# Experts' down units requested on ScalarE's DMA queue instead of SyncE's

## The chip, the cores and the metric

One Trainium2 chip, one of its cores. The metric is the device time of one execution in microseconds (us); lower is better. Engines: TensorE (PE), VectorE (DVE), ScalarE (ACT), GpSimd (POOL) and SyncE (SP). DMA transfers are requested by SyncE, ScalarE or GpSimd; each of the three has a queue of its own, and all share the core's 16 DMA engines.

## The reference

One step of an encoder layer over 1024 prompt tokens and 8 x 16 sample tokens (1152 rows of 1024). A mixer block (attention with forget gates, a recurrent branch, gates, output projection) is followed by a hierarchical mixture of experts: each token picks one of 4 groups, and 2 of the 8 experts in it. Only the experts matter here:

```
def expert_block(args):
    xblk, e = args
    return (jax.nn.silu(xblk @ w1[e]) * (xblk @ w3[e])) @ w2[e]
```

There are 32 experts. `w1` and `w3` are 1024 x 512 each, `w2` is 512 x 1024, all float32, so 6 MiB of weights are read for each expert, 192 MiB in all, whatever the routing. The products are computed at float32 accuracy.

## The kernel before

The last of the kernel's blocks (from line 2249) does the output projection, the routing, the experts and the final sum. The experts are a loop over `s` from 0 to 31, one expert a turn with up to 128 rows (further blocks of an expert with more rows run in a loop behind it).

**Units.** The weights of an expert come in six units of 1 MiB (128 partitions x 2048 floats): u0 and u1 are `w1` (gate), u2 and u3 `w3` (up), u4 and u5 `w2` (down). `place(u, s)` (line 419) gives each unit the place in SBUF that the same unit of the expert before had, and the count that the place's semaphore must have reached. Apart from the first and the last expert, u0 and u1 are in places 4 and 5 (tile `region3`), u2 and u3 in 0 and 1, u4 and u5 in 2 and 3 (tile `region1`). Each place is single: a unit goes through four steps there.

1. It is requested by `load_units` (line 2280) on SyncE's queue, once `e_mm{w}` says that TensorE is done with the unit of the expert before.
2. ScalarE copies it to its high half, `ew_hi` (`split`, line 2460), once it has landed.
3. VectorE subtracts that from the raw unit and writes the low half, `ew_lo`, over the raw one (`split` of VectorE, line 2755, shown under line 456).
4. TensorE multiplies with both halves, three matmuls for each of four slices: 12 a unit (lines 2989 to 2991 for u0 to u3, 3022 to 3024 for u4 and u5). The last one raises `e_mm{w}`.

**Orders.** All engines run a fixed order written out by hand. In turn `s`, TensorE does the gate and up units of `s` (`gate_up`), transposes the rows of `s + 1` (line 2979), does the down units of `s - 1` (`down`) and transposes the hidden values of `s` (line 3007). ScalarE does `put_h(s - 1)`, the splits of u4 and u5 of `s - 1`, `silu(s)`, the splits of u0 and u1 of `s + 1`, `put_x(s + 1)` (line 2468, the transposed rows), the split of u2, `put_y(s - 1, 0)` (line 2489, the first half of the result of `s - 1`), the split of u3 and `put_y(s - 1, 1)`. VectorE follows with the low halves in the same order; between those of u0 and u1 it does `gated(s)` (line 2774) and its part of `put_x(s + 1)`. GpSimd gathers the rows of `s + 2` (line 2352) and scatters the results of `s - 2` (line 2357).

SyncE's order in the loop is u0 to u3 of `s + 1`, then u4 and u5 of `s`, which is the order in which TensorE lets go of the places.

Of the kernel before, what the change touches and what calls it, by code (L numbers as in the profile page):

```python
# [13 lines left out]
P = 128  # L14
# [48 lines left out]
def trunk(nc, a, o):  # L63

    (y_p, y_s, k_p, v_p, lf_p, cv_p, h_p, k_s, v_s, lf_s, cv_s, h_s) = o
    with ExitStack() as ctx:
        sems = {}

        def sem(name):
            if name not in sems:  # L70
                sems[name] = nc.alloc_semaphore(name=name)
            return sems[name]
# [24 lines left out]
        def view(region, off, *dims):  # L97
            n = 1
            for d in dims:
                n *= d  # L100
            assert off + n <= region.shape[1], (off, n)
            v = region[:, off:off + n]
            if len(dims) == 2:
                v = v.rearrange("p (x y) -> p x y", x=dims[0])
            if len(dims) == 3:
                v = v.rearrange("p (x y z) -> p x y z", x=dims[0], y=dims[1])
            return v
# [53 lines left out]
        w1, w3, w2 = a["w1"][0], a["w3"][0], a["w2"][0]  # L161
# [9 lines left out]
        def spread(row, parts=P):  # L171

            return row.broadcast_to([parts, row.shape[-1]])

        def cut(rows_, like):

            return rows_ if len(like.shape) == 2 else rows_.rearrange("p (a n) -> p a n", a=like.shape[1])
# [231 lines left out]
        ew = [view(R, UNIT * k, 4, 512) for _, R, k in raw_at]  # L409
# [9 lines left out]
        def place(u, s):  # L419

            if not isinstance(s, int):
                return u, s
            if s == 0 and u < 4:
                return u, 0
            if s == NE - 1 and u >= 4:
                return u, NE - 1
            w = (u + 4) % NU
            return w, (s - 1 if w >= 4 else s + 1 if w in (2, 3) else s)
# [641 lines left out]
        for p in range(MOD_FROM, CH - 1):  # L1070
            u, w = 4 * (p - MOD_FROM), p * PER_PAIR + 4
            mod_at[w, "s"], mod_at[w, "b"] = (u, u + 1), (u + 2, u + 3)
        w = (CH - 1) * PER_PAIR
# [1175 lines left out]
        with nc.Block() as block:  # L2249


            @block.sync
            def _(e):

                def rows_in(j, at):
                    e.dma_start(xo[j], cut(xp[bass.ds(at, P), :], xo[j])).then_inc(sem(f"xo_in{j}"), 16)
                e.dma_start(N2, spread(a["norm2"])).then_inc(sem("n2_in"), 16)
                for j in range(2):
                    rows_in(j, j * P)
                for t in range(2, NT):  # L2260
                    j, n = t % 2, t // 2
                    e.wait_ge(sem(f"out_mm{j}"), n)
                    if t == 2 * NG // P:
                        e.wait_ge(sem("mix_st0"), G3 * CH // 2 * 16)
                        e.wait_ge(sem("mix_st_last"), 16)
                    e.dma_start(mt[j], mix_tile(t * P)).then_inc(sem(f"mt{j}"), 16)
                    e.wait_ge(sem(f"x1_made{j}"), n)
                    if t < LAST:
                        rows_in(j, t * P)
                    else:  # L2270
                        e.dma_start(xo[j], cut(xs, xo[j])).then_inc(sem(f"xo_in{j}"), 16)

                def unit_of(ex_id, u):

                    if u < 4:
                        w = (w1, w3)[u // 2][ex_id]
                        return w.rearrange("a (p c) f -> p (a c) f", p=P)[:, 4 * (u % 2):4 * (u % 2) + 4, :]
                    return w2[ex_id].rearrange("a (p c) (k n) -> p (a c k) n", p=P, n=512)[:, 4 * (u - 4):4 * (u - 3), :]

                def load_units(ex_id, s, units):  # L2280
                    for u in units:
                        w, n = place(u, s)
                        if not isinstance(n, int) or n:
                            e.wait_ge(sem(f"e_mm{w}"), n)
                        e.dma_start(ew[w], unit_of(ex_id, u)).then_inc(sem(f"eu_in{w}"), 16)
                e.wait_ge(sem("h2_made1"), PT_ // 2)
                load_units(slice(0, 1), 0, (0, 1))
                e.wait_ge(sem("out_mm0"), PT_ // 2 + 1)
                for b in range(DB):
                    e.dma_start(G2[1][b * DS:(b + 1) * DS], spread(mod_d[b + 1:b + 2, bass.ds(5 * D, D)], DS)).then_inc(sem("g2_in"), 16)  # L2290
                e.wait_ge(sem("h2_made0"), PT_ // 2 + 2)
                load_units(slice(0, 1), 0, (2, 3))
                e.dma_start(G2[0], spread(mod_d[0:1, bass.ds(5 * D, D)])).then_inc(sem("g2_in"), 16)
                e.wait_ge(sem("lg_mm1"), PT_ // 2)
                e.wait_ge(sem("lg_mm0"), PT_ // 2 + 1)
                e.dma_start(NF, spread(a["norm_f"].rearrange("(a d) -> a d", a=1))).then_inc(sem("g2_in"), 16)
                for s in range(NE):
                    if s + 1 < NE:
                        load_units(slice(s + 1, s + 2), s + 1, range(4))
                    load_units(slice(s, s + 1), s, (4, 5))  # L2300

                e.wait_ge(sem("meta"), 1)
                more = e.value_load(meta[0:1, MORE:MORE + 1], min_val=0, max_val=MORE - 1)
                with e.Fori(0, MORE) as i:
                    with e.If(i < more):
                        ex_id = e.value_load(meta[0:1, bass.ds(i, 1)], min_val=0, max_val=NE - 1)
                        load_units(bass.ds(ex_id, 1), i + NE, range(NU))

                e.wait_ge(sem("y_out0"), 16 * (NE // 2))
                e.wait_ge(sem("y_out1"), 16 * (NE // 2 - 1))  # L2310
                e.wait_ge(sem("yx_out"), (more + 1) * 16)

                for t in range(NT):
                    for k in range(2):
                        e.dma_start(y01[k][t], y2_d[k * TOK + t * P:k * TOK + (t + 1) * P, :]).then_inc(sem(f"y{k}_in{t}"), 16)
                for t in range(NT):
                    e.wait_ge(sem("o_made"), t + 1)
                    to = y_s.rearrange("b t d -> (b t) d") if t == PT_ else y_p[0, t * P:(t + 1) * P, :]
                    e.dma_start(to, out_t[t % RING]).then_inc(sem(f"o_out{t % RING}"), 16)
                for j in range(RING):  # L2320
                    e.wait_ge(sem(f"o_out{j}"), 16 * len(range(j, NT, RING)))
# [77 lines left out]
            def _(e):  # L2399
# [55 lines left out]
                def split(u, s):  # L2455
                    w, n = place(u, s)
                    e.wait_ge(sem(f"eu_in{w}"), n * 16 + 16)
                    if not isinstance(n, int) or n:
                        e.wait_ge(sem(f"e_mm{w}"), n)
                    act(ewh[w], ew[w], ACT.Copy).then_inc(sem(f"eu_hi{w}"), 1)  # L2460
# [16 lines left out]
                def put_h(s):  # L2477
                    e.wait_ge(sem("eh_T"), s + 1)
                    act(hidden_at(s)[0], PS[:, 4, :].rearrange("p (c n) -> p c n", c=DE // P), ACT.Copy).then_inc(sem("hhT_A"), 1)

                def put_y(s, k):
                    j = s % 2 if isinstance(s, int) else 0
                    if k == 0 and not isinstance(s, int):
                        e.wait_ge(sem("yx_out"), (s - (NE - 1)) * 16)
                    elif k == 0 and s >= 2:
                        e.wait_ge(sem(f"y_out{j}"), s // 2 * 16)
                    w, n = place(5, s)
                    e.wait_ge(sem(f"e_mm{w}"), n + 1)
                    act(yo[j][:, 512 * k:512 * (k + 1)], PS[:, 5 + k, :], ACT.Copy).then_inc(sem("yo_A"), 1)  # L2489
# [10 lines left out]
                for s in range(NE):  # L2500
                    if s:
                        put_h(s - 1)
                        split(4, s - 1)
                        split(5, s - 1)
                    if s == 0:
                        split(0, 1)
                    silu(s)
                    if s + 1 < NE:
                        if s:
                            split(0, s + 1)  # L2510
                        split(1, s + 1)
                        put_x(s + 1)
                        split(2, s + 1)
                    else:
                        split(4, s)
                        split(5, s)
                        put_h(s)
                    if s:
                        put_y(s - 1, 0)
                    if s + 1 < NE:  # L2520
                        split(3, s + 1)
                    if s:
                        put_y(s - 1, 1)
# [3 lines left out]
                with e.Fori(0, MORE) as i:  # L2527
                    with e.If(i < more):
                        s = i + NE
# [567 lines left out]
```

## Time and profile before

| | us |
|---|---|
| median of 3 runs | 2117.08 |
| lowest and highest | 2110.23, 2119.09 |
| the profiled execution | 2114.38 |
| its span in the trace | 2112.7 |

| engine | busy us | share of the span |
|---|---|---|
| TensorE matmul | 2029.6 | 96% |
| TensorE weight load | 1747.6 | 83% |
| VectorE | 1334.4 | 63% |
| ScalarE | 1076.2 | 51% |
| GpSimd | 385.9 | 18% |

SyncE's queue (q1) moves 382.42 MB of 415.19 MB. The profiled execution's time stands 2.7 us below the median, within the spread of the three runs. Busy shares are averages over the whole program; the experts are its last third, from about 1484 us, and views of that stretch are the ones that bear on this change.

### The profile page before, as it was taken

Reading aid. Unit: us, or ns where it says so; the run is one execution under the profiler, and the core shown is the slowest. Engines: PE = TensorE matmul, PEld = TensorE weight load, DVE = VectorE, ACT = ScalarE, POOL = GpSimd, SP = SyncE. Lnnn points to the kernel's source line nnn. Section 1 sums busy time; section 2 is a strip of 40 time slices with the busy share of each in tenths; the row PEclk is TensorE's granted clock in tenths of the full one; section 3 lists DMA queues with packets and bytes.
Section 4 is the critical chain, followed back from the end, with each engine's and each line's share of the span. In section 5 each row is a group of like instructions: output and inputs, shape, how many; then the busy total and the mean of one; then the engine's idle time right before and its main releaser. Section 6 shows DMA issues by size and latency. Waiting matters only on the chain. (4 is left out here: it accounts for less than half of the span.)

```text
span 2112.7 us, 30707 instructions
## 1 busy us (share of the span) xinstructions
PE 2029.6 (96%) x11914; PEld 1747.6 (83%) x11914; DVE 1334.4 (63%) x1832; ACT 1076.2 (51%) x1420; POOL 385.9 (18%) x280
## 2 busy tenths in 40 slices
PE   7999999999988999999999999999999999999996
PEld 5888888877755999989999999787788888888882
DVE  5523666666573356574353444477899888888885
ACT  4422444434354355573343333222688787777874
POOL 2101110001011122220010011231113232221215
PEclk9999999999999999999999999998999999999998
DMA  9113222343478111144454487335899999999987
GB/s 297 60 63 104 62 62 62 92 144 104 130 248 234 33 43 42 33 132 136 136 171 133 139 240 191 114 115 195 310 369 380 379 382 387 394 386 382 378 318 279
DMA packets 259346, 415.19 MB, mean 197 GB/s; under 512 B 23947, under 2 KB 200867, under 8 KB 234510
## 3 DMA queue, kind: packets, MB, share of 16 engines
q1 hardware_dynamic: 245858, 382.42, 52.8%
q0 software_dynamic: 10944, 24.01, 3.1%
q10 hardware_dynamic: 2412, 6.94, 0.9%
q8 instruction: 91, 1.49, 0.3%
q14 instruction: 41, 0.34, 0.0%
HBM read 381.87 MB, written 45.66 MB: 202 GB/s over the span
## 5 line engine op out<-in xcount | busy, mean ns | idle before, releaser
L456 DVE TENSOR_TENSOR ew_lo<-region,ew_hi 128x2048 fp32r<-128x2048 f32 x192 | 432.2, 2286 | 22.0 <-ACT ew_hi L2460 21.5
L2460 ACT ACTIVATE ew_hi<-region 128x2048 fp32r<-128x2048 f32 x192 | 367.8, 1919 | 116.0 <-DMA region<-in_w 114.2
L456 DVE TENSOR_TENSOR wm_lo<-weights,wm_hi 128x1024 fp32r<-128x1024 f32 x91 | 124.7, 1373 | 143.7 <-ACT wm_hi L1552 142.7
L2989 PE MATMUL PS<-ew_lo,xT_hi 128*128 128x512 f32 x512 | 202.1, 395 | 6.3 <-issue 4.8
L2991 PE MATMUL PS<-ew_hi,xT_hi 128*128 128x512 f32 x512 | 199.8, 390 | 0.0
L2990 PE MATMUL PS<-ew_hi,xT_lo 128*128 128x512 f32 x512 | 199.3, 389 | 0.0
L1552 ACT ACTIVATE wm_hi<-weights 128x1024 fp32r<-128x1024 f32 x92 | 97.1, 1057 | 126.1 <-DMA weights<-in_w_pa 70.6
L1406 ACT ACTIVATE region<-region,small 128x896 f32<-128x896 f32 (+7 forms) x128 | 98.4, 770 | 84.0 <-DVE small L1710 83.9
L463 PE MATMUL PS<-h_lo,wx_hi 128*128 128x384 f32 x384 | 133.1, 347 | 1.0 <-POOL wx_lo L456 1.0
L1710 DVE CUSTOM_DVE_ANT_0 region<-PS,region 128x896 f32<-128x896 f32 (+7 forms) x128 | 92.3, 755 | 61.7 <-PE PS L1981 60.8
L463 PE MATMUL PS<-h_lo,wm_hi 128*128 128x384 f32 x384 | 128.7, 335 | 0.3 <-ACT region L1581 0.3
L464 PE MATMUL PS<-h_hi,wx_lo 128*128 128x384 f32 x384 | 128.9, 336 | 0.0
L465 PE MATMUL PS<-h_hi,wx_hi 128*128 128x384 f32 x384 | 128.8, 335 | 0.0
L465 PE MATMUL PS<-h_hi,wm_hi 128*128 128x384 f32 x384 | 128.4, 334 | 0.0
L464 PE MATMUL PS<-h_hi,wm_lo 128*128 128x384 f32 x368 | 122.9, 334 | 0.0
L2989 PEld LDWEIGHTS PS<-ew_lo,xT_hi 128*128 128x128 f32 x512 | 96.3, 188 | 27.5 <-issue 7.4
L2357 POOL DMA_INDIRECT y_d<-weights,slots x32 | 72.7, 2272 | 252.6 <-ACT weights L2489 246.9
L2991 PEld LDWEIGHTS PS<-ew_hi,xT_hi 128*128 128x128 f32 x512 | 96.1, 188 | 20.4
L2990 PEld LDWEIGHTS PS<-ew_hi,xT_lo 128*128 128x128 f32 x512 | 96.2, 188 | 19.0
L2352 POOL DMA_INDIRECT weights<-h_d,slots x32 | 68.8, 2151 | 217.1 <-PE PS L2979 194.5
L3022 PE MATMUL PS<-ew_lo,hhT_hi 128*128 128x512 f32 x248 | 99.3, 401 | 0.0
L3024 PE MATMUL PS<-ew_hi,hhT_hi 128*128 128x512 f32 x248 | 97.0, 391 | 0.0
(454 smaller groups left out, 4893.4 us busy)
## 6 DMA issues: line engine op xcount, KB each, us to landing
region<-in_w SPq DMA_DIRECT2D x192, 1024.0 KB, 7.6
region<-in_w_mod SPq DMA_DIRECT2D x23, 1024.0 KB, 7.7
weights<-in_w_gate SPq DMA_DIRECT2D x46, 512.0 KB, 3.9
weights<-in_w_in SPq DMA_DIRECT2D x36, 512.0 KB, 4.0
weights<-in_w_pb SPq DMA_DIRECT2D x24, 512.0 KB, 3.7
weights<-in_w_pa SPq DMA_DIRECT2D x24, 512.0 KB, 3.7
region<-in_x_prompt SPq DMA_DIRECT2D x16, 512.0 KB, 5.0
region<-F_d SPq DMA_DIRECT2D x16, 512.0 KB, 6.7
```

What stands on the lines that cost most here:

```text
L456: return eng.tensor_tensor(lo, x, hi.bitcast(F32), ALU.subtract)
L463: mm(out, lh(c), rl(c), start=c == 0, stop=False)
L464: mm(out, ll(c), rh(c), start=False, stop=False)
L465: last = mm(out, lh(c), rh(c), start=False, stop=c == CH - 1)
L1406: act(row, row, ACT.Exp, scale=-1.0, bias=mn[:, u:u + 1], accum_out=ls[:, u:u + 1]).then_inc(sem(f"exp{hh}"), 1)
L1552: act(wmh[mix_slot[k]], wm[mix_slot[k]], ACT.Copy).then_inc(sem(f"wm_hi{mix_slot[k]}"), 1)
L2460: act(ewh[w], ew[w], ACT.Copy).then_inc(sem(f"eu_hi{w}"), 1)
L2989: mm(out, lh(c), ewl[w][:, c, :], start=first and c == 0, stop=False)
L2990: mm(out, ll(c), ewh[w][:, c, :], start=False, stop=False)
L2991: last = mm(out, lh(c), ewh[w][:, c, :], start=False, stop=end and c == 3)
L3022: mm(out, hi[:, c, :], ewl[w][:, q, :], start=c == 0, stop=False)
L3024: last = mm(out, hi[:, c, :], ewh[w][:, q, :], start=False, stop=c == 3)
```

## The change

In the loop over the experts SyncE requests only u0 to u3 of the next expert; u4 and u5 are left on its queue for the last expert alone. For the experts 0 to 30 they are requested by a new function of ScalarE, `down_units(s)`, two DMAs with the same waits on `e_mm` and the same source, place and semaphore. It is called in turn `s`, behind `put_y(s - 1, 0)` and ahead of the split of u3. The blocks behind the loop keep all six requests on SyncE.

```
@@ SyncE
                 for s in range(NE):
                     if s + 1 < NE:
                         load_units(slice(s + 1, s + 2), s + 1, range(4))
-                    load_units(slice(s, s + 1), s, (4, 5))
+                    else:
+                        load_units(slice(s, s + 1), s, (4, 5))
@@ ScalarE
+                def down_units(s):
+                    for u in (4, 5):
+                        w, n = place(u, s)
+                        e.wait_ge(sem(f"e_mm{w}"), n)
+                        e.dma_start(ew[w], w2[slice(s, s + 1)].rearrange("a (p c) (k n) -> p (a c k) n", p=P, n=512)[:, 4 * (u - 4):4 * (u - 3), :]).then_inc(sem(f"eu_in{w}"), 16)
...
                     if s:
                         put_y(s - 1, 0)
                     if s + 1 < NE:
+                        down_units(s)
                         split(3, s + 1)
```

SyncE's queue at the start of the loop, before: `region3<-in_w1` are u0 and u1, `region1<-in_w3` u2 and u3, `region1<-in_w2` u4 and u5.

```order
276 L2285 DMA region3<-in_w1 128x2048 x2
277 L2285 DMA region1<-in_w3 128x2048 x2
278 L2285 DMA region1<-in_w2 128x2048 x2
279 L2285 DMA region3<-in_w1 128x2048 x2
280 L2285 DMA region1<-in_w3 128x2048 x2
```

The same place on SyncE now:

```order
276 L2285 DMA region3<-in_w1 128x2048 x2
277 L2285 DMA region1<-in_w3 128x2048 x2
278 L2285 DMA region3<-in_w1 128x2048 x2
279 L2285 DMA region1<-in_w3 128x2048 x2
```

The pair of `in_w2` between the gate and up units is gone from this queue.

ScalarE in one turn before, from the split of u2 on: `ew_hi0` and `ew_hi1` are u2 and u3, `ew_hi2` and `ew_hi3` are u4 and u5, `ew_hi4` and `ew_hi5` are u0 and u1; `weights<-PS` under line 2489 is `put_y`, under 2475 `silu`.

```order
752 L2460 ACTIVATE ew_hi0_86<-region1 128x2048
753 L2489 ACTIVATE weights<-PS 128x512
754 L2460 ACTIVATE ew_hi1_87<-region1 128x2048
755 L2489 ACTIVATE weights<-PS 128x512
756 L2479 ACTIVATE hhT_hi_94<-PS 128x512
757 L2460 ACTIVATE ew_hi2_88<-region1 128x2048
758 L2460 ACTIVATE ew_hi3_89<-region1 128x2048
759 L2475 ACTIVATE weights<-PS 128x512
```

The same place on ScalarE now (line numbers past 2297 are one higher, from here on seven):

```order
754 L2496 ACTIVATE weights<-PS 128x512
755 L2486 DMA region1<-in_w2 128x2048 x2
756 L2461 ACTIVATE ew_hi1_87<-region1 128x2048
757 L2496 ACTIVATE weights<-PS 128x512
758 L2480 ACTIVATE hhT_hi_94<-PS 128x512
759 L2461 ACTIVATE ew_hi2_88<-region1 128x2048
760 L2461 ACTIVATE ew_hi3_89<-region1 128x2048
```

The two requests stand behind the first `put_y`; between them and the first use of what they bring lie one split, one `put_y` and `put_h`.

## Rows read from the trace of the kernel before

**Rows 1.** Windows, 150 us of the experts: busy us of PE, PEld, DVE, ACT, POOL, clock, DMA.

```profile
1700.00:1850.00 150.00, 149.85 (x705) 125.12 (x704) 132.57 (x77) 119.00 (x92) 40.32 (x17) 1.00 1.00 387
```

**Rows 2.** Chain that ended last: start us, us, what; row transposes, and one late expert.

```profile
1511.11 0.88 PE PS L2979 x8
...
1583.47 0.88 PE PS L2979 x8
...
1601.23 0.88 PE PS L2979 x8
...
1875.78 1.00 issue
...
2032.43 0.88 PE PS L2979 x8
```

**Rows 3.** Timeline of ScalarE: start us, us, operation, [idle before, releaser].

```profile
1872.60 1.92 ACT L2460 ACTIVATE ew_hi<-region 128x2048 fp32r<-128x2048 f32 x1 [1.79 <-DMA region<-in_w]
1874.42 1.00 ACT L2468 ACTIVATE xT_hi<-PS 128x1024 fp32r<-128x1024 f32 x1
1875.32 1.90 ACT L2460 ACTIVATE ew_hi<-region 128x2048 fp32r<-128x2048 f32 x1
```

**Rows 4.** Timeline of VectorE in the same turn.

```profile
1870.84 2.29 DVE L456 TENSOR_TENSOR ew_lo<-region,ew_hi 128x2048 fp32r<-128x2048 f32 x1 [0.36 <-ACT ew_hi L2460]
1873.05 0.68 DVE L2774 TENSOR_TENSOR weights<-weights,PS 128x512 f32<-128x512 f32 x1
1875.45 1.22 DVE L456 TENSOR_TENSOR xT_lo<-PS,xT_hi 128x1024 fp32r<-128x1024 f32 x1 [1.73 <-ACT xT_hi L2468]
```

**Rows 5.** Waits, 1480 to 2030: who for whom, total us, times, longest us.

```profile
ACT ew_hi L2460 <- DMA region<-in_w: 108.0, 124, 1.9
PE PS L2989 <- issue: 4.8, 7, 1.8
```

**Rows 6.** Timeline around 1714: TensorE starts an expert, ScalarE's `put_y`, GpSimd's scatter.

```profile
1714.33 0.48 PE L2989 MATMUL PS<-ew_lo,xT_hi 128*128 128x512 f32 x1
...
1714.56 0.57 ACT L2489 ACTIVATE weights<-PS 128x512 f32<-128x512 f32 x1
...
1718.39 3.13 POOL L2357 DMA_INDIRECT y_d<-weights,slots  x1 [6.49 <-ACT weights L2489]
```

**Rows 7.** SyncE's requests of u4, u5 (each with its landing) and u0.

```profile
L2285 SPq DMA_DIRECT2D region<-in_w x1: 328/328/328, 1711.4 to 1711.4; - x1
...
DMA to landing us min/median/max: 7.8/7.8/7.8
...
L2285 SPq DMA_DIRECT2D region<-in_w x1: 327/327/327, 1714.1 to 1714.1; - x1
...
DMA to landing us min/median/max: 7.5/7.5/7.5
...
L2285 SPq DMA_DIRECT2D region<-in_w x1: 328/328/328, 1717.4 to 1717.4; - x1
```

**Rows 8.** A request on idle DMA engines, and windows of 2 us (last: DMA share, GB/s).

```profile
L2285 SPq DMA_DIRECT2D region<-in_w x1: 327/327/327, 1503.0 to 1503.0; - x1
...
DMA to landing us min/median/max: 5.2/5.2/5.2
...
1502.00:1504.00 2.00, 2.00 (x11) 1.00 0.13 33
1504.00:1506.00 2.00, 2.00 (x11) 1.00 0.85 254
1872.00:1874.00 2.00, 2.00 (x10) 1.00 1.03 436
```

**Rows 9.** ScalarE's 64 KB request near 650 us, beside SyncE's cache loads.

```profile
L1491 ACTq DMA_DIRECT2D region<-out x1: 317/317/317, 650.1 to 650.1; - x1
...
DMA to landing us min/median/max: 8.5/8.5/8.5
...
L262 SPq DMA_DIRECT2D region<-in_cache_v x2: 1212/3911/6610, 647.6 to 654.3; - x2
...
DMA to landing us min/median/max: 9.5/14.7/19.6
```

**Rows 10.** DMA queues, 1700 to 1900: packets, MB, share of 16 engines.

```profile
q0 software_dynamic: 3188, 7.24, 9.3%
```

More of the change, by code:

```diff
@@ L2299, in _ @@
                         load_units(slice(s + 1, s + 2), s + 1, range(4))
-                    load_units(slice(s, s + 1), s, (4, 5))
+                    else:
+                        load_units(slice(s, s + 1), s, (4, 5))
                 e.wait_ge(sem("meta"), 1)
@@ L2479, in put_h, with down_units @@
                     act(hidden_at(s)[0], PS[:, 4, :].rearrange("p (c n) -> p c n", c=DE // P), ACT.Copy).then_inc(sem("hhT_A"), 1)
+                def down_units(s):
+                    for u in (4, 5):
+                        w, n = place(u, s)
+                        e.wait_ge(sem(f"e_mm{w}"), n)
+                        e.dma_start(ew[w], w2[slice(s, s + 1)].rearrange("a (p c) (k n) -> p (a c k) n", p=P, n=512)[:, 4 * (u - 4):4 * (u - 3), :]).then_inc(sem(f"eu_in{w}"), 16)
                 def put_y(s, k):
@@ L2520, in _ @@
                     if s + 1 < NE:
+                        down_units(s)
                         split(3, s + 1)
```

## Prediction

> **What bounds the kernel now.** I read the windows of the experts' stretch first. TensorE is busy for all of it at the full clock, 2.4 GHz (granted 1.00), and the DMA engines are busy for all of it too, at 387 GB/s [rows 1]. So two resources are full at once, and the question is which of them a change may touch. The chain of waits answers for TensorE: it is nearly all matmuls, and the transposes of rows at the head of two neighbouring experts are 1601.23 - 1583.47 = 17.76 us apart, the time of an expert without any wait. From the transposes at 1511.11 to those at 2032.43 there are 29 experts, so 17.98 us each [rows 2]. Only 29 x 0.22 = 6.4 us of waiting are in the stretch, of which the table of waits shows 4.8 us ahead of the first gate matmul [rows 5]. More than that cannot be won there.
>
> Where those few us come from shows how thin the cover is. At 1872.60 the split of u1 starts, having waited 1.79 us for the DMA; `put_x` follows on ScalarE at 1874.42, then VectorE's part at 1875.45, which ends at 1876.67, and TensorE, idle since 1875.78 for 1.00 us, starts the expert at 1876.78 [rows 2 to 4]. From the landing of u1 to the next expert's start there are thus 4.2 us, and nothing can shorten them. ScalarE waits for the DMA 124 times, 108.0 us in all [rows 5]; it is idle there and loses nothing, but a unit that lands a little later is late at once.
>
> **When the requests go out.** Count from TensorE's start of an expert, 1714.33 [rows 6]. Before, u4 of the same turn went out at 1711.4, 2.9 us ahead of it, and landed 7.8 us later, at 1719.2. u5 went out at 1714.1, so at -0.2. u0 of the next expert went out at 1717.4, so at 3.1 [rows 7], and u1 one unit of matmuls later (2.7 us, the distance of u4 and u5), at 5.8; both go on doing so, since TensorE's order sets them.
>
> In the change both stand behind ScalarE's first `put_y`. That one starts at 1714.56 [rows 6] and holds ScalarE for some 0.5 us, so u4 goes out at about 0.75 and u5 one issue (0.33 us) later, at 1.1. The two waits on `e_mm` cost nothing, because `put_y` has already waited for the later of the two. Thus u4 is 3.7 us and u5 1.3 us later than before. The issues add 0.7 us to ScalarE's turn, ahead of the split of u3; ScalarE is busy 119.00 us of 150 [rows 1], so idle for 3.7 us of a turn, which hides them. SyncE has two requests less and was waiting anyway: nothing gained.
>
> **What a request costs.** On idle engines one unit lands in 5.2 us; the request at 1503.0 finds the engines 13% busy until 1504 and 85% from then on, so the data starts some 1.2 us behind the request [rows 8]. A unit is 1.05 MB. At 387 GB/s [rows 1] it takes 2.7 us, at 436, the best 2 us that I found [rows 8], 2.4; I take 2.6, which leaves 1.4 us behind the data. GpSimd's queue has 9.3% of the time [rows 10], 0.093 x 17.98 = 1.7 us an expert, about 0.8 each for gather and scatter. Six units and these are 17.3 us of 17.98: there is no room for a hole. But the change makes one. Before, u4 was queued while u3 was still moving. Now, at 2.0 (0.75 + 1.2), the queue has run dry.
>
> **How the two queues share.** u5 is now in competition with u0 and u1. This decides the size, and the trace bounds it. Near 650 us ScalarE's small request of 64 KB landed in 8.5 us, while SyncE's loads around it landed in 9.5 to 19.6 us [rows 9]. Strict order of arrival would have made it as slow as they were (about 14.7), immediate service far quicker. So the queues share, and I take equal shares.
>
> The Trainium skill ("DMA: Bandwidth & Descriptors", on queues, rings and completion order) says that each DMA engine goes round robin over the queues that have work. By that rule the sum is the one with equal shares below, and against it stands the sum by arrival. The row of 8.5 us lies between the two and nearer to sharing.
>
> With equal shares: from 2.0 until u0's data starts (3.1 + 1.2 = 4.3) ScalarE's queue has the engines alone and moves 2.3 of its 5.2 us of work. The 2.9 left take 5.8 at half rate, as u0 and u1 keep the other queue full: 10.1, with its share of the scatter (start 4.1 after the expert's [rows 6]) 10.6, and landed at 12.0.
>
> From u5's landing the chain is: its split on ScalarE 1.8, `silu` 0.5, the split of u0 1.9, then VectorE's low half of u0 2.2, `gated` 0.6, its part of `put_x` 1.2, TensorE 0.1 [rows 3, 4]: 8.4 us (ScalarE itself is at `put_x` sooner). Before, u5 landed at 7.3 (-0.2 + 7.5), so 15.7, two us within the 17.76. Now 12.0 + 8.4 = **20.4 us an expert**. The request stands in the same place in the next turn: on ScalarE 1.8 + 0.5 + 1.8 + 1.8 + 0.9 + 1.8 + 0.5 = 9.1 after the landing, 0.7 after the start. So the loop closes on itself, landing, splits, request, landing, and 20.4 is its period. VectorE (132.57 of 150 [rows 1], 15.9 us an expert) and TensorE (17.76) have room in it.
>
> **The sum.** Expert 0's down units cost next to nothing: their place in ScalarE's order is late (about 1500), but the first use has cover. The starts of experts 2 to 31 are 30 periods behind: 30 x (20.4 - 17.98) = 73 us. At the end the hidden transpose of expert 31 stands behind the split of expert 30's u5, 3 us later than before, by the same chain; the last two units are requested as before. Nothing outside the experts changes. 73 + 3 = 76. The profiled execution of 2114.38 becomes 2190, and the median 2117.08 becomes 2193. I say 2190, and for this case 2170 to 2212 (shares of 45 to 55%, unit times 2.4 to 2.7).
>
> **Rivals.**
>
> 1. *Order of arrival.* u4 and u5 are served first: u5 lands at 2.0 + 5.2 + 1.4 = 8.6 and is no longer late (17.0). But the hole stays, and now u1 is: 2.0 + 4 x 2.6 + 0.8 + 1.4 = 14.6, and 4.2 to the start [rows 2 to 4] make 18.8 us an expert. 30 x 0.8 = 25 us: 2142, with 2135 to 2160. For it: the 8.5 us of rows 9 are long for 64 KB. Against it: SyncE's were longer still.
>
> 2. *The hole costs nothing* (the other side: not slower). DMA engines shown as fully busy move 387 GB/s on average and 436 at best; if being busy is mostly waiting in line, two queues might move more together. It decides from here: u5 landed by 17.76 - 8.4 = 9.4 and u1 by 17.76 - 4.2 = 13.6. The latter wants 2.35 us a unit, 446 GB/s, above the best stretch in rows 8. Then the period is 17.76 to 18.0 and the time 2108 to 2120.
>
> 3. *ScalarE's queue is the weaker one.* With a third of the engines, the 2.9 left take 8.7: 13.0, landed near 15, period 23.5: 30 x 5.5 = 165 us, 2280. For it: the slow 64 KB again. Against it: nothing shows the engines preferring SyncE.
>
> A mixed sharing lies between 2142 and 2190.
>
> **Chances.** Equal shares or near it 0.60; order of arrival 0.22; no cost 0.09, of which a gain of more than 0.5% has 0.02 (the 6.4 us of waits are 0.3%); weaker queue 0.09. About 0.5% (10 us) is what a measurement of this kernel can tell from no change. The likeliest gives 2190. The range takes in order of arrival and the mixed cases, and leaves out cases 2 and 3: 2135 to 2220. Faster 0.02, same 0.08, slower 0.90.
>
> **What would show it.** In the changed profile: row transposes 20.4 us apart (18.8 for rival 1); two requests on ScalarE's queue 0.7 to 1.1 us behind each expert's first matmul; u5 landing 11 us behind its request (7.5 for rival 1); ScalarE's longest waits ahead of the splits of u4 and u5 rather than u1; TensorE idle 2 to 3 us ahead of line 2989; DMA share well under 1.00, near 0.87, at 340 GB/s. If u5 lands in under 8.3 us, or the DMA share stays at 1.00, the sharing is wrong and with it the number. If gaps of this size made the granted clock fall, it would be worse than all cases but the third; the gap of about 1 us in rows 2 and its neighbourhood shows no such fall.

## The result, and the profile after

| | before | changed |
|---|---|---|
| median, us | 2116.91 (4 runs) | 2137.76 (4 runs) |
| lowest and highest, us | 2110.23, 2119.09 | 2132.27, 2149.42 |
| span of the profiled execution, us | 2112.7 | 2130.6 |

The ratio is 1.0113, with a 95% interval of 1.0091 to 1.0136: slower by 21 us, where 76 were forecast. The direction was right and the size a good three times too large. Rival 1 had 2142.

The chain that ended last gives the period as in [rows 2] (start us, us, what; L2987 is L2979 of before, the transposes of the next expert's rows, once a turn):

```profile
1504.34 0.88 PE PS L2987 x8
...
1692.08 0.88 PE PS L2987 x8
1709.83 0.88 PE PS L2987 x8
1728.48 0.88 PE PS L2987 x8
1746.74 0.88 PE PS L2987 x8
...
2050.44 0.88 PE PS L2987 x8
```

From 1504.34 to 2050.44 there are 29 experts: 18.83 us each, 0.85 more than before, or 24.8 us in all. (The span grew by only 17.9 us, because the experts began 6.8 us earlier in this execution, in code that the change does not touch.) The periods are uneven: 17.75 us from 1692.08, the floor of TensorE's work, then 18.65 and 18.26, and single ones of more than 21. The forecast had every period at 20.4. (The unevenness alone says nothing about sharing: the one-queue kernel of the first experiment is as uneven, 17.7 to 20.6 us.)

Windows of 140 and 150 us (busy us of PE, PEld, DVE, ACT, POOL, then clock, DMA share, GB/s), beside [rows 1]:

```profile
1560.00:1700.00 140.00, 133.31 (x618) 109.05 (x617) 121.69 (x79) 107.21 (x84) 33.05 (x15) 1.00 0.92 354
1700.00:1850.00 150.00, 142.99 (x668) 118.07 (x666) 124.12 (x72) 110.63 (x87) 37.25 (x16) 1.00 0.95 368
```

TensorE now stands still for 7 us of the 150, and the DMA engines have a hole: share 0.95 at 368 GB/s, where it was 1.00 at 387. The waits, 1480 to 2060 (who for whom, total us, times, longest), beside [rows 5]:

```profile
ACT ew_hi L2461 <- DMA region<-in_w: 138.2, 104, 3.8
DVE ew_lo L456 <- ACT ew_hi L2461: 59.7, 47, 3.4
...
PE PS L2997 <- issue: 14.3, 20, 2.1
...
PE PS L3030 <- DVE ew_lo L456: 7.9, 6, 2.2
```

ScalarE's waits for the DMA rose from 108.0 to 138.2 us. TensorE's wait at the head of an expert rose from 4.8 to 14.3 us. The last row is new: six times TensorE had to wait for the low half of u5 itself (L3030 is the first matmul of a slice of a down unit).

So two units are late, and the turns can be told apart by what ScalarE waited for. In the turn with the longest wait at a start, it is u1:

```profile
1846.88 1.92 ACT L2461 ACTIVATE ew_hi<-region 128x2048 fp32r<-128x2048 f32 x1 [2.27 <-DMA region<-in_w]
1848.70 1.00 ACT L2469 ACTIVATE xT_hi<-PS 128x1024 fp32r<-128x1024 f32 x1
```

The split of u1 waited 2.27 us for its DMA, `put_x` followed at 1848.70, and TensorE started the expert at 1851.06 after 2.12 us of idling. Over the 29 periods, 14 starts waited in this way for u1, 10.9 us in all. Four starts (1.3 us) and the six waits inside `down` (7.9 us) come from u5.

**When the requests go out.** ScalarE's timeline around two turns; TensorE's first gate matmuls of the two are at 1717.31 and 1772.83:

```profile
1714.94 1.00 ACT L2469 ACTIVATE xT_hi<-PS 128x1024 fp32r<-128x1024 f32 x1
1715.85 1.90 ACT L2461 ACTIVATE ew_hi<-region 128x2048 fp32r<-128x2048 f32 x1
1716.31 0.93 ACTq L2486 DMA_DIRECT2D region<-in_w  x2
1717.64 0.59 ACT L2496 ACTIVATE weights<-PS 128x512 f32<-128x512 f32 x1
...
1772.72 0.33 ACTq L2486 DMA_DIRECT2D region<-in_w  x1
1773.06 0.58 ACT L2496 ACTIVATE weights<-PS 128x512 f32<-128x512 f32 x1
1773.10 0.44 ACTq L2486 DMA_DIRECT2D region<-in_w  x1
...
1775.95 0.59 ACT L2480 ACTIVATE hhT_hi<-PS 128x512 fp32r<-128x512 f32 x1
1779.87 1.92 ACT L2461 ACTIVATE ew_hi<-region 128x2048 fp32r<-128x2048 f32 x1 [3.33 <-DMA region<-in_w]
1785.58 1.92 ACT L2461 ACTIVATE ew_hi<-region 128x2048 fp32r<-128x2048 f32 x1 [3.79 <-DMA region<-in_w]
```

The requests stand behind `put_y` (L2496) in the program, yet they go out at 1716.31, while the split ahead of `put_y` is still running, and `put_y` itself starts at 1717.64. A DMA request of ScalarE waits for semaphores, that of the `put_y` ahead of it included, but not for the work queued ahead of it: in 24 of 30 turns it goes out 0.1 us behind the end of TensorE's last down matmul, which meets the wait of `put_y`. So in this turn u4 goes out at -1.0, not at +0.75 as I had it; in the second turn at -0.1 (u5 at +0.3). Over all experts the requests of u4 lie between -1.6 and -0.1, -0.7 on average.

The second turn is one of the long ones: u5, requested at 1773.10, lands at 1785.58, 12.5 us later. The chain goes right through it:

```profile
1773.10 12.46 DMA region<-in_w
...
1785.58 1.93 ACT ew_hi L2461
...
1787.53 2.30 DVE ew_lo L456
...
1789.87 0.50 PE PS L3030
...
1792.89 0.61 PE PS L3015 x4
1793.50 0.43 issue
1793.93 0.47 PE PS L2997
```

From the landing to the next expert's first matmul are 1793.93 - 1785.58 = 8.35 us; the prediction's chain had 8.4. The piece of 0.43 us is no part of the path shown, through u5's own matmuls: TensorE stood idle there until VectorE was done with its part of `put_x`, the end of the path that the prediction had named:

```profile
1787.53 4.57 DVE L456 TENSOR_TENSOR ew_lo<-region,ew_hi 128x2048 fp32r<-128x2048 f32 x2 [3.42 <-ACT ew_hi L2461]
1792.02 0.68 DVE L2782 TENSOR_TENSOR weights<-weights,PS 128x512 f32<-128x512 f32 x1
1792.61 1.22 DVE L456 TENSOR_TENSOR xT_lo<-PS,xT_hi 128x1024 fp32r<-128x1024 f32 x1
```

These are the low halves of u5 and u0, `gated` and `put_x`, which ends at 1793.83. The path through TensorE's down matmuls is thus only 0.4 us shorter. The turn took 1793.93 - 1772.83 = 21.1 us. That is equal sharing as forecast, and more. But it is one kind of turn among several. ScalarE's requests from 1500 to 2040 (the profile tells the landings of the u5 requests only):

```profile
L2486 ACTq DMA_DIRECT2D region<-in_w x58: 334/390/805, 1510.7 to 2038.3; - x58
...
DMA to landing us min/median/max: 7.2/9.7/12.5
```

### The profile page after: what moved, and what is told of

Same layout as the page of the kernel before. It is cut to its first block and busy times, and to the rows that moved or that the text cites. A ratio compares the mean times of both kernels' runs of the same rounds, so it can differ in the third digit from the quotient of the medians.

```text
span 2130.6 us, 30707 instructions
## 1 busy us (share of the span) xinstructions
PE 2030.8 (95%) x11914; PEld 1744.1 (82%) x11914; DVE 1333.6 (63%) x1832; ACT 1073.4 (50%) x1420; POOL 379.9 (18%) x280
## 5 line engine op out<-in xcount | busy, mean ns | idle before, releaser
L2997 PE MATMUL PS<-ew_lo,xT_hi 128*128 128x512 f32 x512 | 202.9, 396 | 15.4 <-issue 14.3
L2997 PEld LDWEIGHTS PS<-ew_lo,xT_hi 128*128 128x128 f32 x512 | 96.6, 189 | 38.1 <-issue 17.9
L2999 PEld LDWEIGHTS PS<-ew_hi,xT_hi 128*128 128x128 f32 x512 | 96.4, 188 | 20.6
L3030 PE MATMUL PS<-ew_lo,hhT_hi 128*128 128x512 f32 x248 | 100.9, 407 | 7.9 <-DVE ew_lo L456 7.9
L2353 POOL DMA_INDIRECT weights<-h_d,slots x32 | 62.4, 1951 | 216.3 <-PE PS L2987 193.5
```

Of the source, the lines that this page charges most:

```text
L2997: mm(out, lh(c), ewl[w][:, c, :], start=first and c == 0, stop=False)
L2999: last = mm(out, lh(c), ewh[w][:, c, :], start=False, stop=end and c == 3)
L3030: mm(out, hi[:, c, :], ewl[w][:, q, :], start=c == 0, stop=False)
```

## The experiments

Two theories. *Lateness:* u4's request is about 2.5 us later, the DMA engines run dry, and what follows is late, whichever queue it is on. *Sharing:* u0 and u1 on the other queue take turns with u5 and hold it up. The first three kernels test them; the fourth tests where the waits of the kernel before came from.

**All on SyncE's queue, but late.** The kernel before, with one more wait:

```
                 for s in range(NE):
                     if s + 1 < NE:
                         load_units(slice(s + 1, s + 2), s + 1, range(4))
+                        w, n = place(5, s)
+                        e.wait_ge(sem(f"e_mm{w}"), n)
                     load_units(slice(s, s + 1), s, (4, 5))
```

> All requests stay on SyncE's queue; u4 of experts 0 to 30 waits for TensorE to be done with u5's place as well, so both down units go out together, about 0.3 us ahead of the next expert's first matmul (the changed kernel: -0.7 and -0.3 on average; before: -2.9 and -0.2). Lateness theory (the hole in front of u4 costs the time): about as slow as the changed kernel, 18.8 us an expert, ratio 1.009 to 1.013. Sharing theory (u0 and u1 on the other queue hold up u5): one queue serves in order, u5 lands 7.5 us behind its request, ratio 1.000 to 1.004.

Measured: 1.0103 (1.0081 to 1.0124), 2134.9 us, 18.78 us an expert. The requests of u4 went out at -3.1 to -0.2, -1.2 on average, and not at -0.3. One queue, nothing to share with, and the whole loss is there: sharing is not needed for a loss of this size. Whether it has a part in the changed kernel, this run does not tell.

**Only u5 on ScalarE's queue.** The changed kernel, with:

```
                     if s + 1 < NE:
                         load_units(slice(s + 1, s + 2), s + 1, range(4))
+                        load_units(slice(s, s + 1), s, (4,))
...
                 def down_units(s):
-                    for u in (4, 5):
+                    for u in (5,):
```

> u4 is requested by SyncE as before (its order: u0 to u3 of the next expert, then u4), only u5 by ScalarE behind the first put_y. Lateness theory: u4 goes out at -2.9 again, no hole, ratio 1.000 to 1.003. Sharing theory: u5 still takes turns with u0 and u1 of the other queue, but only its own 2.6 us of work is exposed; u5 lands 8 to 10 us behind its request, ratio 1.003 to 1.009.

Measured: 0.9992 (0.9979 to 1.0006), 17.98 us an expert. u5 landed 7.9 us behind its request in the median and 11.1 at most, against 7.6 and 9.0 in the kernel before: somewhat later now and then, at no cost that can be measured.

**Both on ScalarE's queue, u4 early.** The changed kernel, with:

```
                         put_x(s + 1)
+                        down_units(s, (4,))
                         split(2, s + 1)
...
                     if s + 1 < NE:
-                        down_units(s)
+                        down_units(s, (5,))
                         split(3, s + 1)
```

> Both down units on ScalarE's queue, but u4 is requested ahead of the split of u2, where TensorE has just let go of its place (about -2.9 to -2.4), u5 stays behind the first put_y (about -0.3). Lateness theory: back to 18.0 us an expert, ratio 1.000 to 1.003. Sharing theory: u4 is through before u0 arrives, u5 is not; as e2, 1.003 to 1.009.

Measured: 0.9992 (0.9982 to 1.0002), 17.99 us an expert; 60 requests on ScalarE's queue, median landing 7.6 us. They go out at 1706.39 and 1709.20 in one turn, u5 just behind TensorE's last down matmul and u4 2.8 us, one unit, ahead of it. The window of 1700 to 1850 has the DMA engines full again:

```profile
1700.00:1850.00 150.00, 148.86 (x702) 124.15 (x702) 130.72 (x75) 117.07 (x92) 38.66 (x17) 1.00 0.99 385
```

The very same two requests on the very same queue cost nothing once u4 goes out when its place comes free. It was their place in the order that cost time. ScalarE's two issues a turn are free as well.

**`put_x` ahead of the split of u1, in the kernel before.**

```
-                        split(1, s + 1)
-                        put_x(s + 1)
+                        if s:
+                            put_x(s + 1)
+                            split(1, s + 1)
+                        else:
+                            split(1, s + 1)
+                            put_x(s + 1)
```

> The kernel before, with put_x(s + 1) of ScalarE ahead of the split of u1 (from s = 1 on). If the 6.4 us of waits of the kernel before come from the chain landing of u1, split, put_x, first matmul, they go: all periods 17.76, ratio 0.996 to 0.998. If VectorE or the DMA engines set them, ratio 0.999 to 1.001.

Measured: 0.9961 (0.9946 to 0.9976), 2105.92 us, 17.77 us an expert. The 6.4 us of waits were the chain landing of u1, split, `put_x`, first matmul; this is the fastest kernel of the study.

Next: why a request that is late by 2.5 us costs 0.85 us an expert, and which unit is late. Is it that the DMA engines, nearly full, never make good the hole, or that four units must go through one after another from the late request on?

**Half of u2.** From expert 2 on only half of u2 is read; both halves of its place are filled from it, by two instructions of half the size on ScalarE and on VectorE.

```
+                        if u == 2 and isinstance(s, int) and s > 1:
+                            e.dma_start(ew[w][:, 0:2, :], unit_of(ex_id, u)[:, 0:2, :]).then_inc(sem(f"eu_in{w}"), 16)
...
+                    if u == 2 and isinstance(s, int) and s > 1:
+                        act(ewh[w][:, 2:4, :], ew[w][:, 0:2, :], ACT.Copy)
+                        act(ewh[w][:, 0:2, :], ew[w][:, 0:2, :], ACT.Copy).then_inc(sem(f"eu_hi{w}"), 1)
...
```

> The changed kernel; from expert 2 on only half of u2 is loaded, and both halves of its place are filled from that half (so these experts' up product is not the reference's). ScalarE, VectorE and TensorE do the same work; the DMA engines have 0.5 MB, 1.3 us, less an expert, ahead of the hole. If the loss is that the DMA engines, full before, cannot make good the hole (throughput): 16.0 us of DMA work in 17.76, back to ratio 0.998 to 1.003. If it is a burst behind a dry queue (u4, u5, u0 and u1 must go through from the late request on, however little there was ahead of it): unchanged, 1.008 to 1.012.

Measured: 1.0115 (1.0082 to 1.0148), 19.06 us an expert in the profiled execution, in which the clock cost up to 5.1 us (3.4 in the changed kernel; see the last section). Its windows:

```profile
1560.00:1700.00 140.00, 131.93 (x606) 108.34 (x605) 118.27 (x86) 101.37 (x86) 26.62 (x15) 0.99 0.85 323
1700.00:1850.00 150.00, 142.30 (x657) 117.19 (x657) 123.32 (x79) 110.56 (x95) 25.65 (x16) 0.99 0.87 330
```

The DMA engines have 13 to 15% of the time to spare and the kernel is as slow as the changed one. It is not throughput.

**Half of u0.** The same edit with `u == 0`.

> As the last, but u0 is halved, a unit inside the burst (those experts' gate product is not the reference's). Both theories: u1, and u5 where it takes turns with u0, land 1.3 us sooner; ratio 0.998 to 1.003. If it stays at 1.008 or more, neither holds.

Measured: 0.9982 (0.9966 to 0.9997). Half a MB less, but inside the burst, and the loss is gone:

```profile
1560.00:1700.00 140.00, 138.08 (x652) 115.00 (x651) 126.64 (x89) 110.79 (x94) 32.20 (x16) 1.00 0.91 344
1700.00:1850.00 150.00, 149.57 (x710) 125.28 (x709) 133.71 (x85) 121.31 (x102) 28.51 (x17) 1.00 0.95 362
```

In the second window TensorE is full at a DMA share of 0.95, the share at which the changed kernel loses 7 us of 150. What counts is the burst behind the late request: u4, u5, u0 and u1.

**`put_x` ahead of the split of u1, in the changed kernel.** The edit of the fourth run.

> The changed kernel with put_x(s + 1) of ScalarE ahead of the split of u1 (from s = 1 on). If u1's landing is what is late (u1, split, put_x, first matmul, 4.2 us): the chain becomes 1.5 us or more shorter, ratio 0.996 to 1.002. If u5's landing is (u5, its split, silu, split of u0, VectorE's low half of u0, gated, put_x, 8.4 us): that chain stays, ratio 1.006 to 1.011.

Measured: 1.0133 (1.0102 to 1.0164); no gain at all. TensorE's waits, 1480 to 2060 (L3034 is the first matmul of a slice of a down unit, L3001 that of a gate unit):

```profile
PE PS L3034 <- DVE ew_lo L456: 15.9, 12, 2.5
...
PE PS L3001 <- issue: 8.0, 15, 1.8
```

The waits at an expert's start fell from 14.3 to 8.0 us and in the 29 periods none of them is behind u1 any more; those for u5's low half rose from 7.9 to 15.9 us. What one chain gave back the other took.

**The same, with everything late on SyncE's queue.** The first run's edit and the fourth's.

> All requests on SyncE's queue, u4 late (as the first run, 1.0103), and put_x ahead of the split of u1. With one queue in order the late unit should be u1, whose chain through put_x is 4.2 us: moving put_x takes 1.5 us or more off it, ratio 0.996 to 1.003, unlike the changed kernel (two queues), where the same move gave 1.0133 because there u5 is late. If it stays near 1.010, u1's chain is not what is late with one queue either.

Measured: 1.0010 (0.9998 to 1.0023), 18.20 us an expert. So the two late kernels are equally slow for reasons that are not the same. With one queue the burst ends with u1, and u1 is late; a shorter chain behind it brings 1.0103 down to 1.0010. (Against the kernel before with `put_x` moved as well, 17.77 us an expert, the late request still costs 0.43 us.) With two queues u1 and u5 are both late, u5 landing up to 12.7 us behind the expert's start where it was 8.4 at most before; with u1's chain shortened, u5's longer one (8.4 us) keeps the whole loss. The second queue does matter: it makes a unit late that can't be mended by this edit.

**Both on ScalarE's queue, u4 early, and `put_x` ahead.**

> Both down units on ScalarE's queue with u4 requested early (as in the earlier run, 0.9992), and put_x ahead of the split of u1. If the place of the requests is all that matters and the queue nothing: as the kernel before with put_x moved, ratio 0.995 to 0.998. If taking turns costs the cover that is gained: 0.999 to 1.002.

Measured: 0.9977 (0.9960 to 0.9994), 17.92 us an expert, against 0.9961 and 17.77 us with all on SyncE's queue. The intervals overlap; a small cost of sharing is possible and not shown.

**The requests where I had put them.** In the changed kernel a wait holds them back until the first `put_y` is done.

```
                     if s + 1 < NE:
+                        if s:
+                            e.wait_ge(sem("yo_A"), 2 * s - 1)
                         down_units(s)
```

> The changed kernel, but ScalarE waits for its own first put_y to be done (yo_A) before it requests the down units, so that they go out where my prediction had put them, at about +0.8 and +1.2 from the expert's first matmul, instead of -0.7 and -0.3 as the changed kernel does on average. If the equal sharing of the prediction was right and only the request time was wrong: 20.4 us an expert, ratio 1.030 to 1.038. If order of arrival holds: u1 lands 1.5 us later than in the changed kernel, about 19.5 to 20 us an expert at most, 1.018 to 1.028.

Measured: 1.0223 (1.0199 to 1.0247), 19.47 us an expert. One turn of ScalarE, whose expert starts at 1707.96 (next at 1726.58):

```profile
1708.30 0.59 ACT L2496 ACTIVATE weights<-PS 128x512 f32<-128x512 f32 x1
1708.92 1.35 ACTq L2486 DMA_DIRECT2D region<-in_w  x2
1710.38 1.92 ACT L2461 ACTIVATE ew_hi<-region 128x2048 fp32r<-128x2048 f32 x1 [1.49 <-issue]
...
1714.03 1.92 ACT L2461 ACTIVATE ew_hi<-region 128x2048 fp32r<-128x2048 f32 x1 [0.77 <-DMA region<-in_w]
1718.09 1.91 ACT L2461 ACTIVATE ew_hi<-region 128x2048 fp32r<-128x2048 f32 x1 [2.15 <-DMA region<-in_w]
```

Now they do go out at +1.0 (0.9 on average, 0.2 later than I had assumed). u5 lands at 1718.09, so at 10.1, and the next expert starts 8.5 us later. The prediction had 12.0 for a request at 0.75. Over the 29 periods u5 lands at 9.1 to 13.3, 10.6 on average. So the request time was the first part of the error and the sharing the second: u5 lands in this turn 4.1 us behind u4, where equal shares would need about 5. The ratio lies in the range that I had given for order of arrival, and yet u5 is later than that rule has it (8.6 for a request at 0.75): the sharing is between the two.

**Two steps further.** `down_units(s)` of the changed kernel behind the second `put_y`.

> The changed kernel with the two requests behind the second put_y, one split and one put_y further (about 2.3 us later; as the sequencer runs ahead of ScalarE's work, at +0.5 to +2.5). At 8.4 us behind u5's landing each us of delay is a us an expert: 20 to 21 us, ratio 1.025 to 1.045, above the run with the wait if the requests go out later than there.

Measured: 1.0279 (1.0256 to 1.0301), 19.92 us an expert. In one turn the requests go out at +1.6 and +2.0 (1755.98 against 1754.40); over all, u4's at 0.0 to 2.3, 1.35 on average. The series by u4's request time, as an average over the experts, is: -3.15 17.98 us, -0.68 18.83, +0.94 19.47, +1.35 19.92. Each us of lateness costs about 0.35 us an expert in the first step, 0.4 in the second, and 1.1 in the last. One us for each, as I had expected, is what only the last step shows, where u5's chain sets most of the turns; that last figure rests on two averages 0.4 us apart.

## Why the prediction was wrong, point by point

- *What bounds the kernel.* Right. TensorE's floor of 17.76 us held in every kernel, and the 6.4 us of waits were u1's chain of 4.2 us: moving `put_x` took them away.
- *When the requests go out.* **Wrong, and the first part of the miss.** "That one starts at 1714.56 [rows 6] and holds ScalarE for some 0.5 us, so u4 goes out at about 0.75": the request does not stand in line behind ScalarE's work. It waits only for semaphores, the last of which TensorE raises at the end of `down`, so it went out at -1.6 to -0.1. With the request held back to +0.9 the kernel took 19.47 us an expert instead of 18.83: 0.64 of the 1.57 us an expert that were forecast too much.
- *The two issues of ScalarE are hidden, the waits on `e_mm` free.* Right: with u4 early, 1.00.
- *There is no room for a hole.* The hole is real (share 0.92 to 0.95). But its cost is not lost throughput: with 13% to spare the kernel stayed as slow. It is the lateness of four units behind a late request.
- *Equal shares.* **Mis-sized, the second part.** At about the request time that I had assumed, u5 landed at 10.1 in the turn shown, at 10.6 on average and not at 12.0, and the period was 19.47, not 20.4: 0.93 of the 1.57 us. In the changed kernel u5 landed at 6.6 to 12.7, 9.3 on average. Some turns share fully (12.5 us behind the request), others hardly (7.2). The 8.5 us of [rows 9] lay between the two rules, as I had written, and I took one of them. What decides it from turn to turn stays open; no run tried it.
- *The chain of 8.4 us.* Right, where u5 is the unit that is waited for: 8.35 in the turn shown, 8.5 in that with the wait. (The terms as written add up to 8.3.) In most turns of the changed kernel it was not: 14 starts waited for u1, by the chain of 4.2 us, and it was mainly the longest turns that waited for u5. That u5 sets every turn was the mechanism behind 20.4, and it did not come.
- *The request returns to the same place, so the period is 20.4.* Half right. A long turn is often followed by a short one (21.1 and 18.6, 21.4 and 17.9); why was not tested. Only their mean counts.
- *Order of arrival, 2142.* Its number came out, 18.8 us an expert, and its mechanism, u1 late, fits the one-queue kernel and about half of the changed kernel's waits (10.9 us behind u1, 9.2 behind u5). The agreement is partly luck: the requests went out earlier than this rival too had assumed, and with them at about that time it did not hold (19.47).
- *The chances.* 2137.8 lies inside the range of 2135 to 2220 that I gave for all cases and outside that of my own case, 2170 to 2212.
- *The signs.* Forecast: requests at 0.7 to 1.1, u5 landing 11 us behind its request, DMA share near 0.87 at 340 GB/s. Measured: -1.6 to 0.3, 9.7 us in the median (7.2 to 12.5), 0.92 and 0.95 at 354 and 368 GB/s. ScalarE's longest waits did stand ahead of the splits of u4 and u5 (3.3 and 3.8 us).
- *The granted clock.* The sum had no term for it, since the gap of 1 us in the kernel before showed no fall. It fell twice in the changed kernel, for 3.4 us at most; see below.

## What to carry to other kernels

When a request moves to another queue, read first when it goes out: not where it stands among the engine's work, but when its semaphores are met, and give it the place in the order where its buffer comes free. In this kernel, with its DMA engines full, a late request did not cost bandwidth but lateness for the units of the burst behind it; find the last of them, count the chain to the engine that bounds the kernel, and try to shorten that chain. Here one such move (`put_x`) was worth 0.4% in the kernel before and 0.9% with one late queue, and nothing in the changed kernel, where a second chain was as late: count the other late units too.

## What the runs showed of the hardware

A DMA request of ScalarE overtook the activations ahead of it: it went out at 1716.31, 1.3 us before the start of the `put_y` that stands ahead of it in the program, and 0.1 us behind TensorE's last down matmul.

The granted clock fell twice in the changed kernel, each time at the end of a stall of TensorE or within 1 us of it (2.12 and 1.81 us). Around the first of them, TensorE's matmuls and windows of 2 us (PE busy, clock, DMA share, GB/s):

```profile
1851.06 0.77 PE L2997 MATMUL PS<-ew_lo,xT_hi 128*128 128x512 f32 x1 [2.12 <-issue]
1851.63 0.63 PE L2998 MATMUL PS<-ew_hi,xT_lo 128*128 128x512 f32 x1
1852.05 0.63 PE L2999 MATMUL PS<-ew_hi,xT_hi 128*128 128x512 f32 x1
```

```profile
1846.00:1848.00 2.00, 2.00 (x10) 1.00 1.00 422
1848.00:1850.00 2.00, 0.94 (x7) 1.00 0.72 295
1850.00:1852.00 2.00, 0.94 (x2) 0.72 0.68 209
1852.00:1854.00 2.00, 2.00 (x6) 0.50 0.97 385
1854.00:1856.00 2.00, 2.00 (x9) 0.93 1.01 426
```

TensorE had been idle for 2.12 us; then the clock was 0.50, which is 1.2 GHz, and matmuls came every 0.43 us instead of every 0.23. Summed over the stretch (1 minus the clock, in windows of 2 us, 1510 to 2040) this is 3.4 us in the changed kernel, 1.7 in the late one on SyncE's queue, and nothing before. So at most 3.4 of the 24.8 us are clock, not waiting. Not every stall of this size did it: none followed the one of 2.25 us at 1789.87 of the changed kernel, and the kernel with the wait had twelve of 1.3 to 2.2 us and no fall at all. What decides it, no run tried.
